# The second block's attention heads taken in pairs on halves of the TensorE array

## The chip, the cores and the metric

One core of one Trainium2 chip runs the whole program. The metric is the device time of one execution in microseconds; the times shown are of three runs of the kernel before, and one further execution was profiled.

## The reference, cut to what matters

Two transformer blocks run one after the other on 512 tokens of width 1024, in float32. The change lies in the attention branch of the second block: 8 heads of width 64, three dilated windows that are merged into one softmax over all 512 keys (a pair of query and key counts once for each window that holds it, so the logarithm of that count is added to the score; where it is zero, -1e30 is).

```
q, k, v, a, g = split(rmsnorm(x, g_mix) @ w_in_2)        # 8 heads of 64; conv branch of 512
q, k = partial_rotary(q), partial_rotary(k)
s = q @ k.T * 64 ** -0.5 + log(count)                    # per head, 512 x 512
o = softmax(s) @ v
u = silu(layernorm(depthwise_conv31(a * sigmoid(g))))
x = x + concat(o, u) @ w_out_2
```

## The kernel before, in words

Five engines run lists of instructions that the program writes out in order; each waits on semaphores. Large products are made three times in fp32r (high weights by high input, by low input, low weights by high input). ScalarE makes the high parts of the weights (`high_ahead`, L1235), GpSimd the low ones (`pool_low_to`, L2505).

In `token` the input is stationary and the weights move: four banks of 128 tokens by 512 columns, two input blocks of 128 a call, lines L715, L716 and L720 in the profile. The stage `qkv` has three such projections (c = 0, 1, 2 for q, k, v), each of four calls (g = 0, 2, 4, 6) of four tiles; `out` is the output projection.

Attention is plain fp32, and each such matmul is two records of the profile, as two passes of the moving operand; a transpose (L760, `transpose`) is one. After `qkv` a loop runs over the 8 heads (`tensor`, from L1093 on). For each, TensorE
- transposes the 16 blocks of 128x128 of the probabilities (L760), 4 into a bank; ScalarE copies each bank out (L1639),
- makes the next head's scores (`att_scores`, L1079): 4 matmuls of 512 columns, a full array with half of the stationary rows zero (`qz` holds the queries of even heads above zeros, of odd heads below zeros),
- makes the head's values (L1108): 16 matmuls, transposed probabilities stationary, 64 columns of v moving.

VectorE adds the band and takes the row maximum in one instruction (`maxima`, L2377, followed by reading the accumulator), scales it (L2379), ScalarE makes the exponentials with their sums (`exps`, L1610), and VectorE divides the values out of PSUM (L2394, L2397). Two heads on, the result is transposed (`turn_output`), split by ScalarE (L1278) and VectorE (L1747) into the high and low input of `out`.

VectorE also makes the depthwise convolution beside all this, 124 taps of 128x512 (`some_taps`, L2332, L2334) placed by hand; `rotate` (L2357 to L2362) is the rotary embedding of q or k, after which `turn_rotated` transposes it. After head 3 the convolution's result is transposed (`ct`), normalised over its width (VectorE, with a square root on ScalarE), after head 5 transposed back (`cn`); ScalarE applies Silu (L1261) and makes the high part (L1263), VectorE the low part (L1747).

PSUM has 8 banks; `take` hands out the next one of a named ring and makes TensorE wait until its last reader is done. Bank 7 holds the convolution's sum.

The first block has matmuls that use parts of the array. L841: 128 rows by 32 columns, quarter q = j % 4, two matmuls (i = 0, 1), thus four passes, in a row on one quarter before the next j. L860: 128 rows by 64 columns, halves taken in turn, 64 moving columns. L878: 64 rows by 128 columns, halves in turn, 63 moving columns. L871 is a full array with 64 moving columns beside them.

Of the kernel before, what the change touches and what calls it, by code (L numbers as in the profile page):

```python
# [6 lines left out]
F32 = mybir.dt.float32  # L7
# [148 lines left out]
def build(nc, io, out):  # L156
    with ExitStack() as ctx:
# [146 lines left out]
        qz = [part(aa, 8192 + 2048 * i, AT, S) for i in range(2)]  # L304
# [4 lines left out]
        probs2 = [part(aa, 19064 + 2048 * i, TT, S) for i in range(2)]  # L309
        r_diag, r_row = part(aa, 19064, TT, P), aa[:, 23160:23160 + S]  # L310
        rt = scr[:, 0:2, :].rearrange("p a b -> p (a b)").rearrange("p (n t h c) -> p n t h c", n=4, t=TT, h=H2)
        probT, o_tok = qk_tok[1], qk_tok[0]
# [23 lines left out]
        mx2 = [sm[:, i, 0:TT] for i in range(2)]  # L336
        den2 = [sm[:, 2 + i, 0:TT] for i in range(2)]
        rd2 = sm[:, 4, 0:TT]
# [63 lines left out]
        token_blocks("out", io["w_out_2"][0], 0, D, KD, (4, 6, 0, 2))  # L402
# [81 lines left out]
        H2I = [(h, i) for h in range(H2) for i in range(TT)]  # L484
# [22 lines left out]
        r_mm, at_s, at_v = products("att_products_done", "r_row", "scores", "values")  # L507
# [71 lines left out]
        qz_zero, up_zero = signal("qz_zero", 1), signal("upad_zero", 1)  # L579
# [6 lines left out]
        at_max, at_neg, at_p = (signal(n, H2I) for n in ("att_max", "att_neg", "att_p"))  # L586
        pT_out = signal("pT_out", H2I)
        o_out = signal("o_out", H2)
# [112 lines left out]
        def token(key, kt, hi, lo, ready, free, banks=(0, 1, 2, 3)):  # L701
# [7 lines left out]
            for t, b in enumerate(banks):  # L709
# [83 lines left out]
        def tensor():  # L793
# [281 lines left out]
            def att_scores(h):  # L1075
                for i in range(TT):
                    ps = take("misc", ("as", h, i), at_max[h, i])
                    pe.wait_ge(*k_out.all)
                    te.matmul(ps[:, :], qz[h % 2][:, h // 2, i * P:(i + 1) * P], kT[:, h // 2, :], start=True, stop=True).then_inc(*at_s.up((h, i)))  # L1079

            def turn_output(f):
                pe.wait_ge(*o_out[2 * f + 1])
                transpose(("o", f), [o_tok[:, t, f * P:(f + 1) * P] for t in range(TT)], o_ls[f])

            for c in range(3):
# [1609 lines left out]
```

## Time and profile before

| | us |
|---|---|
| median of 3 runs | 1599.09 |
| lowest, highest | 1596.44, 1599.93 |
| the profiled execution | 1599.26 |
| its span on the core | 1597.4 |
| TensorE busy | 1577.5 (99%) |
| VectorE, ScalarE, GpSimd busy | 749.3, 635.9, 684.7 |
| mean granted clock of TensorE | 0.992 |

The span runs from the program's first to its last profiled instruction; the execution's own time lies 1.86 us above it. Matmul records start where the hardware says and end by a model, so two records of one engine can overlap. Where matmuls follow one another, the difference of two starts is what one costs.

### The profile page before, as it was taken

To read this page: it belongs to the slowest core of one execution; us is meant where nothing else is said; L and a number is where in the kernel's file an instruction comes from. 1 tells how busy PE (TensorE), PEld (TensorE's weight loads), DVE (VectorE), ACT (ScalarE), POOL (GpSimd) and SP (SyncE) were. 2 spreads that over 40 slices of the span, in tenths; PEclk is the share of its full clock that TensorE was granted. 3 is DMA by queue.
4 is the path that set the end of the run, shared out by engine and by line. 5 is a ranking of instruction groups with operands and counts; after the bars stand their busy time and mean duration, and the time that the engine had idled before them with its cause. 6 is when DMAs were issued, how large, how long until landed. Compare 5 with 4: busy or idle time off the path is not lost.

```text
span 1597.4 us, 19154 instructions
## 1 busy us (share of the span) xinstructions
PE 1577.5 (99%) x7560; PEld 1292.4 (81%) x7560; DVE 749.3 (47%) x1331; ACT 635.9 (40%) x1144; POOL 684.7 (43%) x518
## 2 busy tenths in 40 slices
PE   8999999999999999999999999999999999999998
PEld 6888867788897888888888887778878888888886
DVE  5999424646676351233217899742442421012103
ACT  3543563453435332233323335672452443224322
POOL 1684233244544444544556363004314444444542
PEclk7999999999999999999999999999999999999999
DMA  8576522278534363333233342002203333233331
GB/s 313 134 113 152 133 80 80 66 225 287 198 100 126 106 187 110 99 93 106 92 120 117 114 118 81 1 14 87 85 27 93 105 92 106 93 93 100 98 102 70
DMA packets 221707, 180.31 MB, mean 113 GB/s; under 512 B 24233, under 2 KB 184361, under 8 KB 221489
## 3 DMA queue, kind: packets, MB, share of 16 engines
q1 hardware_dynamic: 214512, 167.00, 36.0%
q10 hardware_dynamic: 7104, 12.08, 2.3%
q8 instruction: 60, 0.98, 0.3%
q14 instruction: 31, 0.25, 0.1%
HBM read 172.49 MB, written 6.55 MB: 112 GB/s over the span
## 4 chain that ended last, share of the span: by engine, by line
PE 79%; ACT 2%; DVE 2%; POOL 0%; issue 0%; DVEq 0%; ACTq 0%
PE banks L633 13%; PE banks L634 13%; PE banks L639 13%; PE banks L715 9%; PE banks L720 9%; PE banks L716 9%; PE banks L760 2%; PE banks L743 1%; PE banks L745 1%; PE banks L744 1%; PE banks L1108 1%; PE banks L1079 1%; PE banks L1165 1%; PE banks L969 1%; PE banks L1151 0%; PE banks L1152 0%
## 5 line engine op out<-in xcount | busy, mean ns | idle before, releaser
L2505 POOL TENSOR_TENSOR w_lo<-raw,w_hi 128x512 fp32r<-128x512 f32 (+1 forms) x484 | 650.6, 1368 | 864.0 <-ACT w_hi L1235 863.2
L1235 ACT ACTIVATE w_hi<-raw 128x512 fp32r<-128x512 f32 (+1 forms) x484 | 276.0, 619 | 332.7 <-PE banks L720 255.9
L633 PE MATMUL banks<-h_hi,w_hi 128*128 128x512 f32 x936 | 367.0, 392 | 0.0
L634 PE MATMUL banks<-h_lo,w_hi 128*128 128x512 f32 x936 | 364.3, 389 | 0.0
L639 PE MATMUL banks<-h_hi,w_lo 128*128 128x512 f32 x936 | 250.2, 389 | 0.0
L633 PEld LDWEIGHTS banks<-h_hi,w_hi 128*128 128x128 f32 x936 | 175.7, 188 | 38.5 <-issue 2.4
L634 PEld LDWEIGHTS banks<-h_lo,w_hi 128*128 128x128 f32 x936 | 175.8, 188 | 36.6 <-issue 0.7
L639 PEld LDWEIGHTS banks<-h_hi,w_lo 128*128 128x128 f32 x936 | 175.7, 188 | 36.6
L2332 DVE SCALAR_TENSOR_TENSOR banks<-att_area,cols,banks 128x512 f32<-128x512 f32 x116 | 87.6, 755 | 3.9
L715 PE MATMUL banks<-w_hi,u_hi 128*128 128x512 f32 x224 | 87.1, 389 | 0.0
L716 PE MATMUL banks<-w_hi,u_lo 128*128 128x512 f32 x224 | 87.1, 389 | 0.0
L1846 DVE SCALAR_TENSOR_TENSOR x_tok<-banks,sm,x_tok 128x512 f32<-128x512 f32 x16 | 12.0, 749 | 150.3 <-PE banks L720 79.1
L2457 DVE TENSOR_TENSOR rel<-rel 128x512 f32<-128x512 f32 x32 | 23.1, 722 | 100.9 <-ACT rel L1724 100.9
L720 PE MATMUL banks<-w_lo,u_hi 128*128 128x512 f32 x224 | 69.0, 389 | 0.0
L715 PE MATMUL banks<-w_hi,h_hi 128*128 128x512 f32 x160 | 63.1, 395 | 0.0
L716 PE MATMUL banks<-w_hi,h_lo 128*128 128x512 f32 x160 | 62.3, 389 | 0.0
L1865 DVE TENSOR_TENSOR banks<-banks,grow 128x512 f32<-128x512 f32 x14 | 9.8, 697 | 99.8 <-PE banks L720 50.2
L715 PE MATMUL banks<-w_hi,act_hi 128*128 128x512 f32 x136 | 52.9, 389 | 0.0
L716 PE MATMUL banks<-w_hi,act_lo 128*128 128x512 f32 x136 | 52.9, 389 | 0.0
L2275 DVE TENSOR_SCALAR cv_t<-tmp_f,cols 128x512 f32<-128x512 f32 x22 | 12.0, 546 | 79.5 <-ACT tmp_f L1562 79.5
L720 PE MATMUL banks<-w_lo,h_hi 128*128 128x512 f32 x160 | 49.3, 389 | 0.0
L716 PEld LDWEIGHTS banks<-w_hi,u_lo 128*128 128x128 f32 x224 | 42.1, 188 | 8.8
(449 smaller groups left out, 2646.7 us busy)
## 6 DMA issues: line engine op xcount, KB each, us to landing
raw<-in_w_in SPq DMA_DIRECT2D x57, 512.0 KB, 4.4
raw<-in_w_ffn_up SPq DMA_DIRECT2D x44, 512.0 KB, 3.9
raw<-in_w_up SPq DMA_DIRECT2D x32, 512.0 KB, 4.0
raw<-in_w_down SPq DMA_DIRECT2D x32, 512.0 KB, 3.7
ada_ring<-in_w_ada SPq DMA_DIRECT2D x24, 512.0 KB, 5.8
raw<-in_w_ffn_down SPq DMA_DIRECT2D x20, 512.0 KB, 3.7
raw<-in_w_s_glu SPq DMA_DIRECT2D x16, 256.0 KB, 3.1
raw<-in_w_mlstm_down SPq DMA_DIRECT2D x8, 512.0 KB, 7.0
```

The costliest lines, as they stand in the source:

```text
L633: te.matmul(ps, wv[0][:, i, :], rh, start=(i == 0), stop=False)
L634: te.matmul(ps, wv[0][:, i, :], rl, start=False, stop=False)
L639: last = te.matmul(ps, wv[1][:, i, :], rh, start=False, stop=(i == kt - 1))
L715: te.matmul(bank[b][:, :], ah, wv[0][:, i, :], start=g == g_first and i == 0, stop=False)
L716: te.matmul(bank[b][:, :], al, wv[0][:, i, :], start=False, stop=False)
L720: last = te.matmul(bank[b][:, :], ah, wv[1][:, i, :], start=False, stop=g == g_last and i == gn - 1)
L743: te.matmul(bank[b][:, :], ah, wv[0][:, i, :], start=(g + i == 0), stop=False)
L760: last = te.transpose(ps[0:s_.shape[1], i * P:i * P + s_.shape[0]], s_, ident[0:s_.shape[0], 0:s_.shape[0]])
L1235: sc.activation(W_HI[SLOT[key]][:, part_], raw[:, RAW_SLOT[key], part_], ACT.Copy).then_inc(*hi_set.up((key, n_)))
L2332: dve.settle().scalar_tensor_tensor(acc, upad[:, f, j:j + S], w_, acc, ALU.mult, ALU.add).then_inc(*dve.step())
L2457: ve.tensor_tensor(sq, rl, rl, ALU.mult).then_inc(*u_sq.up(m))
L2505: gp_.tensor_tensor(W_LO[s_][:, part_], raw[:, RAW_SLOT[key], part_], W_HI[s_][:, part_].bitcast(F32), ALU.subtract).then_inc(*lo_made.up( ...
```

## The change: two heads side by side

- **Scores by row halves.** Both heads of a pair lie in one block of 128 rows of the transposed queries (`qT`, no zeros) and keys. Head 2p uses rows 0 to 63 of the array, head 2p+1 rows 64 to 127 (`tile_position=(64, 0)`), each into a bank of its own. The fills of zeros on GpSimd and four of ScalarE's eight copies of the queries fall away.
- **Values by column halves, turned round.** v is stationary (128 rows, 64 columns), the transposed probabilities move, 512 columns; head 2p writes partitions 0 to 63 of one bank, head 2p+1 64 to 127. The output comes out transposed, so that `turn_output` falls away.
- **Sums divided out once a pair.** `rd_rows` spreads the 8 columns of reciprocals over 64 partitions each by 8 matmuls against the identity; ScalarE copies that bank to `scr`, VectorE multiplies the values by it once a pair. The high part of `out`'s input is ScalarE's as before, the low part now GpSimd's (`values_lo`).
- **Order.** The loop runs over 4 pairs of 4 steps j: the next pair's scores of row block j, 8 transposes, the values of step j-1. q is turned after the k projection's third call, k after the first tile of v's second call; pair 0's scores stand after four tiles of the v projection. `ct` and `cn` move from the loop into `out`, whose calls now come in the order 0, 2, 4, 6.
- **Other engines.** The maxima take the scale with them (minimum of the negated scores), so that L2379 falls away. VectorE takes 2 of a pair's 8 copies of transposed probabilities. The taps are dealt out anew. The normalisation of the convolution stands behind the loop. ScalarE leaves the high weights of `out`'s second call for pair 3 (`high_ahead("qkv", 2, KD - 2)`).

```
-qz = [part(aa, 8192 + 2048 * i, AT, S) for i in range(2)]
+qT = part(aa, 8192, AT, S)
...
+probs4 = [[aa[:, at_ + S * i:at_ + S * (i + 1)] for i in range(TT)] for at_ in (19064, 21112, 10240)]
+probs4.append([grow[:, 0:S], grow[:, S:2 * S], aa[:, 12288:12288 + S], r_row])
...
-token_blocks("out", io["w_out_2"][0], 0, D, KD, (4, 6, 0, 2))
+token_blocks("out", io["w_out_2"][0], 0, D, KD)
...
+TURNED_BY_DVE = [(h, j) for h, j in H2I if h % 2 and j % 2]
...
+        if between:
+            between(t)
...
+    def att_scores(p_, i, which="score"):
+        for h in (2 * p_, 2 * p_ + 1):
+            r0 = 64 * (h % 2)
+            ps = take(which, ("as", h, i), at_max[h, i])
+            pe.wait_ge(*q_out.all)
+            pe.wait_ge(*k_out.all)
+            te.matmul(ps[:, :], qT[r0:r0 + 64, p_, i * P:(i + 1) * P], kT[r0:r0 + 64, p_, :], start=True, stop=True, tile_position=(r0, 0)).then_inc(*at_s.up((h, i)))
+    def turn_probs(p_, j):
+        for h in (2 * p_, 2 * p_ + 1):
+            pe.wait_ge(*at_p[h, TT - 1])
+            transpose(("p", h, j), [probs4[h % 4][i][:, j * P:(j + 1) * P] for i in range(TT)], pT_out[h, j], "turn")
+    def att_values(p_, j):
+        ps = take("value", ("av", p_), at_norm["normed", p_]) if j == 0 else bank[bank_at["av", p_]]
+        pe.wait_ge(*qkv_out.all)
+        for h in (2 * p_, 2 * p_ + 1):
+            r0 = 64 * (h % 2)
+            pe.wait_ge(*pT_out[h, j])
+            last = te.matmul(ps[r0:r0 + 64, :], v2[:, j, h * 64:(h + 1) * 64], probT[h % 2][:, j, :], start=(j == 0), stop=(j == TT - 1), tile_position=(0, r0))
+        last.then_inc(*at_v.up((p_, j)))
+    def rd_rows(p_):
+        ps = take("turn", ("rd", p_), rd_row_out[p_])
+        pe.wait_ge(*at_norm["rd", p_])
         for i in range(TT):
...
+            for h in (2 * p_, 2 * p_ + 1):
+                r0 = 64 * (h % 2)
+                last = te.matmul(ps[r0:r0 + 64, i * P:(i + 1) * P], att_rd(h, i).broadcast_to([P, 64]), ident[:, :], start=True, stop=True, tile_position=(0, r0))
+        last.then_inc(*at_r.up(p_))
...
+    BETWEEN = {}
+    BETWEEN[2, 2] = lambda t: turn_rotated(1) if t == 0 else att_scores(0, 0, "misc") if t == 3 else None
+    BETWEEN[2, 4] = lambda t: att_scores(0, t + 1, "misc") if t < 3 else None
...
+            token(("qkv", c, g), KD, h_hi, h_lo, h3_ready, lambda c, t: qkv_out[c, t], between=BETWEEN.get((c, g)))
+            if (c, g) == (1, 4):
                 turn_rotated(0)
...
+    ring.update(score=[0, 1, 2, 3], turn=[4, 5], value=[6])
+    turn.update(score=3, turn=1, value=0)
+    for p_ in range(AT):
         for j in range(TT):
...
+            if p_ + 1 < AT:
+                att_scores(p_ + 1, j)
+            turn_probs(p_, j)
+            if j > 0:
+                att_values(p_, j - 1)
+        rd_rows(p_)
+        att_values(p_, TT - 1)
...
+            token(("out", c, g), KD, h_hi, h_lo, cat_ready, lambda c, t: out_r[c, t], between=(lambda t: turn_conv() if t == 2 else None) if (c, g) == (0, 0) else None)
+            if (c, g) == (0, 2):
+                turn_conv_normed()
...
+    def exps(p_, i):
+        for h in (2 * p_, 2 * p_ + 1):
+            x = probs4[h % 4][i]
+            act.wait_ge(*at_max[h, i])
+            sc.activation(x, x, ACT.Exp, bias=att_mx(h, i), scale=-1.0, accum_out=att_den(h, i)).then_inc(*at_p.up((h, i)))
+    def probs_out(p_, j):
+        for h in (2 * p_, 2 * p_ + 1):
+            if (h, j) not in TURNED_BY_DVE:
+                act.wait_ge(*turned["p", h, j])
+                if p_ > 0:
+                    act.wait_ge(*at_v[p_ - 1, j])
+                sc.activation(probT[h % 2][:, j, :], ps_of(("p", h, j))[:, :], ACT.Copy).then_inc(*pT_act.up((h, j)))
+    def rd_row(p_):
...
+        sc.activation(scr[:, p_ % 2, :], ps_of(("rd", p_))[:, :], ACT.Copy).then_inc(*rd_row_out.up(p_))
+    def values_hi(p_):
+        act.wait_ge(*at_norm["normed", p_])
+        sc.activation(h_hi[:, p_, :], scr[:, p_ % 2, :], ACT.Copy).then_inc(*o_hs.up(p_))
...
+            if (c, g) == (2, KD - 2):
+                for i in range(TT):
+                    exps(0, i)
+            else:
+                high_ahead("qkv", c, g)
...
+    for p_ in range(AT):
         for j in range(TT):
...
+            probs_out(p_, j)
+            if p_ + 1 < AT:
+                exps(p_ + 1, j)
+            if j == 0 and p_ > 0:
+                values_hi(p_ - 1)
+            if j == 0 and p_ == AT - 1:
+                high_ahead("qkv", 2, KD - 2)
+        rd_row(p_)
+    values_hi(AT - 1)
+    for t in range(TT):
...
+    high_ahead("out", 0, 0)
+    act_root("cv", TT, 0, 5)
+    act.wait_ge(*o_ls.all)
+    for f in range(AT):
+        turn_biased("cn", f, h_hi[:, AT + f, :], col("cln_g", f), col("cln_b", f), ACT.Silu, cn_sv, cn_hs, cn_ls)
...
-    some_taps(28)
+    some_taps(15)
     rotate(0)
-    some_taps(12)
+    some_taps(22)
     rotate(1)
...
+    some_taps(7)
+    def maxima(p_, i):
+        for h in (2 * p_, 2 * p_ + 1):
+            if p_ >= 2:
+                dve.wait_ge(*turned["p", h - 4, TT - 1])
             dve.wait_ge(*at_s[h, i])
...
+            ve.tensor_tensor_reduce(probs4[h % 4][i], ps_of(("as", h, i))[:, :], band[:, i, :], -HD2 ** -0.5, -NEG, ALU.add, ALU.min, att_mx(h, i)).then_inc(*at_max.up((h, i)))
+    def probs_out(p_, j):
+        for h in (2 * p_, 2 * p_ + 1):
+            if (h, j) in TURNED_BY_DVE:
+                dve.wait_ge(*turned["p", h, j])
+                if p_ > 0:
+                    dve.wait_ge(*at_v[p_ - 1, j])
+                ve.tensor_copy(probT[h % 2][:, j, :], ps_of(("p", h, j))[:, :]).then_inc(*pT_dve.up((h, j)))
+    def reciprocals(p_):
+        dve.wait_ge(*at_p[2 * p_ + 1, TT - 1])
+        ve.reciprocal(att_rd(2 * p_, 0, 2 * TT), att_den(2 * p_, 0, 2 * TT)).then_inc(*at_norm.up(("rd", p_)))
+    def normalise(p_):
+        dve.wait_ge(*at_v[p_, TT - 1])
+        dve.wait_ge(*rd_row_out[p_])
+        ve.tensor_tensor(scr[:, p_ % 2, :], ps_of(("av", p_))[:, :], scr[:, p_ % 2, :], ALU.mult).then_inc(*at_norm.up(("normed", p_)))
+    for i in range(TT):
+        maxima(0, i)
+        some_taps(1)
+    reciprocals(0)
+    some_taps(4)
+    for p_ in range(AT):
+        for j in range(TT):
+            if p_ + 1 < AT:
+                maxima(p_ + 1, j)
+            probs_out(p_, j)
+            some_taps(2 if j == TT - 1 or p_ == AT - 1 else 1)
+        if p_ == AT - 1:
+            some_taps(AT * CW)
+        normalise(p_)
+        if p_ + 1 < AT:
+            reciprocals(p_ + 1)
+    for t in range(TT):
...
-    pool_low_to(INDEX["qkv", 0, 0])
-    pool.wait_ge(*lo_made[("qkv", 0, 0), 1])
-    gp_.memset(qz[0][64:P, :, :], 0.0).then_inc(*pool.step())
-    pool.settle().memset(qz[1][0:64, :, :], 0.0).then_inc(*qz_zero.up())
+    def values_lo(p_):
+        pool.wait_ge(*o_hs[p_])
+        gp_.tensor_tensor(h_lo[:, p_, :], scr[:, p_ % 2, :], h_hi[:, p_, :].bitcast(F32), ALU.subtract).then_inc(*o_ls.up(p_))
+    pool_low_to(INDEX["out", 0, 0])
+    for p_ in range(AT - 1):
+        values_lo(p_)
+    pool_low_to(INDEX["out", 0, 2])
+    values_lo(AT - 1)
```

How the instructions stand on TensorE at the end of the v projection's third call, first before, then in the change. `att_area` is the buffer that holds queries, keys, values and probabilities; `w_hi`, `w_lo`, `h_hi`, `h_lo` are the weights' and input's parts. L715, L716 and L720 of before are L729, L730 and L734 of the change.

```order
L720 MATMUL banks<-w_lo,h_hi 128x512 x2
L1079 MATMUL banks<-att_area 128x512 x4
L715 MATMUL banks<-w_hi,h_hi 128x512
L716 MATMUL banks<-w_hi,h_lo 128x512
L715 MATMUL banks<-w_hi,h_hi 128x512
```

```order
L734 MATMUL banks<-w_lo,h_hi 128x512 x2
L1097 MATMUL banks<-att_area 128x512 x2
L729 MATMUL banks<-w_hi,h_hi 128x512
L730 MATMUL banks<-w_hi,h_lo 128x512
L729 MATMUL banks<-w_hi,h_hi 128x512
L730 MATMUL banks<-w_hi,h_lo 128x512
L734 MATMUL banks<-w_lo,h_hi 128x512 x2
L1097 MATMUL banks<-att_area 128x512 x2
```

The one block of head 0's four scores has become four places with two scores each, one tile of the projection between them.

In the loop on TensorE, the first two heads of before, then the first pair of the change (L760 and L776 are transposes, L1097 scores, L1108 and L1110 values, L1119 the spread reciprocals):

```order
L760 MATMUL banks<-ident,att_area 128x128 x16
L1079 MATMUL banks<-att_area 128x512 x4
L1108 MATMUL banks<-att_area 128x64 x16
L760 MATMUL banks<-ident,att_area 128x128 x16
L1079 MATMUL banks<-att_area 128x512 x4
L1108 MATMUL banks<-att_area 128x64 x16
```

```order
L1097 MATMUL banks<-att_area 128x512 x2
L776 MATMUL banks<-ident,att_area 128x128 x8
L1097 MATMUL banks<-att_area 128x512 x2
L776 MATMUL banks<-ident,att_area 128x128 x8
L1110 MATMUL banks<-att_area 64x512 x2
L1097 MATMUL banks<-att_area 128x512 x2
L776 MATMUL banks<-ident,att_area 128x128 x8
L1110 MATMUL banks<-att_area 64x512 x2
L1097 MATMUL banks<-att_area 128x512 x2
L776 MATMUL banks<-ident,att_area 128x128 x8
L1110 MATMUL banks<-att_area 64x512 x2
L1119 MATMUL banks<-ident,sm 64x128 x8
```

Blocks of 4 and 16 have become groups of 2 and 8, and the kind of matmul now changes at almost every row; a last L1110 x2 of the pair follows.

On ScalarE in the loop, from the copies of the v projection on (L1621, L1677), before and in the change; L1639 and L1650 copy transposed probabilities, L1610 and L1642 are exponentials, L1656 copies the spread reciprocals:

```order
L1621 ACTIVATE att_area<-banks,sm 128x512 x4
L1639 ACTIVATE att_area<-banks 128x512 x4
L1610 ACTIVATE att_area,sm<-att_area,sm 128x512 x4
L1639 ACTIVATE att_area<-banks 128x512 x4
L1610 ACTIVATE att_area,sm<-att_area,sm 128x512 x4
```

```order
L1677 ACTIVATE att_area<-banks,sm 128x512 x4
L1650 ACTIVATE att_area<-banks 128x512 x2
L1642 ACTIVATE att_area,sm<-att_area,sm 128x512
L1642 ACTIVATE grow,sm<-grow,sm 128x512
L1650 ACTIVATE att_area<-banks 128x512
L1642 ACTIVATE att_area,sm<-att_area,sm 128x512
L1642 ACTIVATE grow,sm<-grow,sm 128x512
L1650 ACTIVATE att_area<-banks 128x512 x2
L1642 ACTIVATE att_area,sm<-att_area,sm 128x512 x2
L1650 ACTIVATE att_area<-banks 128x512
L1642 ACTIVATE att_area,sm<-att_area,sm 128x512 x2
L1656 ACTIVATE scr<-banks 128x512
```

Copies and exponentials alternate in ones and twos, so each waits for a step of its own on TensorE or VectorE.

## Rows read from the trace of the kernel before

**Rows 1.** The page: busy time, share and instructions; the chain that ended last.

```profile
PE 1577.5 (99%) x7560; PEld 1292.4 (81%) x7560; DVE 749.3 (47%) x1331; ACT 635.9 (40%) x1144; POOL 684.7 (43%) x518
...
PE 79%; ACT 2%; DVE 2%; POOL 0%; issue 0%; DVEq 0%; ACTq 0%
```

**Rows 2.** Busy time per engine over the loop: start:end, us, engines, granted clock, DMA.

```profile
997.66:1071.89 74.23, 72.42 (x485) 57.50 (x484) 46.39 (x138) 54.23 (x111) 2.49 (x2) 1.00 0.00 1
```

**Rows 3.** Timeline of TensorE, loop's start and end: start, us, engine, line, form, count.

```profile
997.66 1.91 PE L760 MATMUL banks<-ident,att_area 128*128 128x128 f32 x16
999.41 3.60 PE L1079 MATMUL banks<-att_area 128*128 128x512 f32 x8
1002.85 3.68 PE L1108 MATMUL banks<-att_area 128*128 128x64 f32 x32
...
1071.89 0.48 PE L715 MATMUL banks<-w_hi,h_hi 128*128 128x512 f32 x1
```

**Rows 4.** Timeline of TensorE, first block, where parts of the array are used.

```profile
92.83 0.34 PE L841 MATMUL banks<-s5a,grow 128*32 128x128 f32 x4
...
92.83 2.03 PE L841 MATMUL banks<-s5a,grow 128*32 128x128 f32 x64
...
120.28 3.95 PE L860 MATMUL banks<-usys,s5a 128*64 128x64 f32 x128
124.16 0.50 PE L633 MATMUL banks<-h_hi,w_hi 128*128 128x512 f32 x1
...
151.50 3.68 PE L871 MATMUL banks<-usys,s5a 128*128 128x64 f32 x32
155.10 3.79 PE L878 MATMUL banks<-s5a 64*128 64x63 f32 x64
...
155.10 0.33 PE L878 MATMUL banks<-s5a 64*128 64x63 f32 x2
```

**Rows 5.** Timeline of VectorE: the rotation of q, then one maximum and its scaling.

```profile
958.48 1.31 DVE L2357 TENSOR_TENSOR scr<-att_area 128x256 f32<-128x256 f32 x1
...
1001.79 0.68 DVE L2377 CUSTOM_DVE_ANT_0 att_area<-banks,att_area 128x512 f32<-128x512 f32 x1
1002.39 0.08 DVE L2377 DVE_READ_ACCUMULATOR2_ANT sm<- 128x1 f32 x1
1002.51 0.15 DVE L2379 TENSOR_SCALAR sm<-sm 128x1 f32<-128x1 f32 x1
```

**Rows 6.** Groups by line over the loop, VectorE: busy us, mean ns, idle before.

```profile
L2332 DVE SCALAR_TENSOR_TENSOR banks<-att_area,cols,banks 128x512 f32<-128x512 f32 x14 | 10.6, 754 | 0.4
L2397 DVE TENSOR_TENSOR att_area<-banks,sm 128x256 f32<-128x256 f32 x7 | 3.0, 425 | 9.9 <-PE banks L1108 9.8
```

**Rows 7.** Timelines around `out`: VectorE's low part, TensorE's last turned output.

```profile
1055.23 0.69 DVE L1747 SCALAR_TENSOR_TENSOR h_lo<-scr,h_hi 128x512 fp32r<-128x512 f32 x1 [1.43 <-ACT h_hi L1263]
...
1082.91 0.60 PE L760 MATMUL banks<-ident,att_area 128*128 128x128 f32 x4
```

**Rows 8.** Timeline of ScalarE: the last k tile, two exponentials, a head's copies, Silu, high part.

```profile
968.34 0.69 ACT L1621 ACTIVATE att_area<-banks,sm 128x512 f32<-128x512 f32 x1 [0.67 <-PE banks L720]
...
1001.90 0.72 ACT L1610 ACTIVATE att_area<-att_area,sm 128x512 f32<-128x512 f32 x1 [1.41 <-DVE sm L2379]
...
1002.70 0.72 ACT L1610 ACTIVATE att_area<-att_area,sm 128x512 f32<-128x512 f32 x1
...
1007.00 2.07 ACT L1639 ACTIVATE att_area<-banks 128x512 f32<-128x512 f32 x4 [1.91 <-PE banks L760]
...
1053.75 0.78 ACT L1261 ACTIVATE scr<-banks,cols 128x512 f32<-128x512 f32 x1 [0.93 <-PE banks L760]
1054.56 0.63 ACT L1263 ACTIVATE h_hi<-scr 128x512 fp32r<-128x512 f32 x1
```

**Rows 9.** Timeline of TensorE, first scores, inside the v projection.

```profile
988.77 3.59 PE L1079 MATMUL banks<-att_area 128*128 128x512 f32 x8
...
992.43 0.40 PE L716 MATMUL banks<-w_hi,h_lo 128*128 128x512 f32 x1
```

More of the change, by code:

```diff
@@ L585, in build @@
         q_out, k_out = signal("q_out", AT), signal("k_out", AT)
[L586 to L588 removed]
+        at_max, at_p = (signal(n, H2I) for n in ("att_max", "att_p"))
+        pT_act = signal("pT_out_by_act", [k_ for k_ in H2I if k_ not in TURNED_BY_DVE])
+        pT_dve = signal("pT_out_by_dve", TURNED_BY_DVE)
+        pT_out = {k_: (pT_dve if k_ in TURNED_BY_DVE else pT_act)[k_] for k_ in H2I}
+        at_norm = signal("att_rd_and_normed", [(n, p_) for p_ in range(AT) for n in ("rd", "normed")])
+        rd_row_out = signal("rd_row_out", AT)
         o_hs, o_ls = signal("o_hi_set", AT), signal("o_lo_set", AT)
@@ L699, in feature_pair_high, with token @@
                 last.then_inc(*gemm.up(key))
-        def token(key, kt, hi, lo, ready, free, banks=(0, 1, 2, 3)):
+        def token(key, kt, hi, lo, ready, free, banks=(0, 1, 2, 3), between=None):
             stage, c, g = key
@@ L1085, in tensor, with turn_conv_normed @@
+            def turn_conv_normed():
+                pe.wait_ge(*cn_set.all)
+                for f in range(AT):
+                    transpose(("cn", f), [c_tok[:, t, f * P:(f + 1) * P] for t in range(TT)], cn_sv[f], "turn")
+            BETWEEN = {}
+            BETWEEN[2, 2] = lambda t: turn_rotated(1) if t == 0 else att_scores(0, 0, "misc") if t == 3 else None
+            BETWEEN[2, 4] = lambda t: att_scores(0, t + 1, "misc") if t < 3 else None
             for c in range(3):
                 for g in range(0, KD, 2):
-                    token(("qkv", c, g), KD, h_hi, h_lo, h3_ready, lambda c, t: qkv_out[c, t])
@@ L1622, in scalar @@
                     if (c, g) == (2, 0):
-                        act.wait_ge(*qz_zero.all)
-                        for f in range(AT):
-                            act.wait_ge(*turned["rot", 0, f])
-                            b = ps_of(("rot", 0, f))
-                            sc.activation(qz[0][0:64, f, :], b[0:64, :], ACT.Copy).then_inc(*act.step())
-                            sc.activation(qz[1][64:P, f, :], b[64:P, :], ACT.Copy).then_inc(*q_out.up(f))
-                    if (c, g) == (2, 2):
                         for f in range(AT):
@@ new lines, in vector @@
+            reciprocals(0)
[11 more added lines that the diff above has]
+                    reciprocals(p_ + 1)
+            for t in range(TT):
+                dve.wait_ge(*ct_out[t])
+                ve.bn_stats(stats[:, t, :], c_tok[:, t, :]).then_inc(*dve.step())
@@ new lines, in vector @@
+            dve.settle()
+            for t in range(TT):
+                ve.bn_aggr(mv[:, t, :], stats[:, t, :]).then_inc(*dve.step())
+            variance("cv", 0, TT, 5, EPS, False)
+            row_inverse("cv", 0, TT, 5)
+            dve.settle()
+            for t in range(TT):
+                ve.tensor_scalar(c_tok[:, t, :], c_tok[:, t, :], mv[:, t, 0:1], sm[:, 6, t:t + 1], ALU.subtract, ALU.mult).then_inc(*cn_set.up(t))
+            for f in range(AT):
+                low_part(cn_hs, f, h_lo[:, AT + f, :], scr[:, f % NSCR, :], 1.0, h_hi[:, AT + f, :], cn_ls)
```

141 lines of the change are left out of this document (25 added, 116 removed).

## The prediction

> **What bounds the kernel.** The page's first part comes first: TensorE is busy for 99% of the span and carries 79% of the chain that ended last, every other engine stays under half [rows 1]. So the change is read as TensorE's own time, and then as waits that it lays on TensorE. The busy time by windows says the same of the stretch that is rebuilt, the loop over the heads: 74.23 us from the first transposed probabilities to the first matmul of `out`, TensorE busy for 72.42, ScalarE for 54.23, VectorE for 46.39, GpSimd for 2.49, DMA idle, granted clock 1.00, which is the 2.4 GHz level [rows 2]. The timeline shows what a head costs, by differences of starts: 16 transposes 1.75 us, 4 scores 3.44; 16 value matmuls take 3.68 to the end of the last record, 3.51 to where the next work can start [rows 3]. That is 0.109 us a transpose, 0.86 us a score (two passes of 512 columns, 0.43 each) and 0.22 us a value matmul.
>
> Two things stand out in it. A score of 64 contracted rows takes as long as one of 128, since half of its rows are zeros. And a value matmul moves 64 columns, an eighth of a score's 512, but costs a quarter of one: its time is not the moving columns. L871, a full array with 64 moving columns, shows the same, 0.11 us a pass [rows 4].
>
> **Do halves run side by side?** The first block says so. L860 works on column halves with 64 moving columns: 128 passes in 3.95 us, 0.03 us each. One after the other, at the rate of a score (0.43 x 64/512 = 0.054 us a pass), they would take 6.9. L841 works on quarters with 128 columns (0.107 us a pass): 64 passes in 2.03 us where a row of them would take 6.9; four of them fill 0.34 us, hardly more than one. For row halves, which the scores use, the rows say less: L878 starts two passes together (two fill 0.33 us, again hardly more than one), and 64 matmuls take 3.79 us, but at 63 columns that is no proof of doubled streaming. So two scores, or two value matmuls, cost between 0.86 us (side by side) and 1.72 (one after the other). I take 0.86, by L860 and L841, the rows nearest in kind.
>
> **Price of a change of array shape.** L871's 32 passes from 151.50 at 0.11 us would let the next start at 155.01; L878 starts at 155.10, 0.09 later [rows 4]. The first fp32r matmul after L860 lasts 0.50 us instead of 0.39, another 0.11. With 512 columns nothing like these rows exists. I take 0.12 us a change, between 0.09 and 0.15, and 0.30 us for a visit out of a projection and back.
>
> **The change, part by part.**
>
> *Loop.* A pair costs TensorE 4 score groups (3.44), 32 transposes (3.49), 4 value groups (3.44) and 8 spreading matmuls side by side (8 x 0.107 = 0.86): 11.23 us. Four pairs, less pair 0's scores, which are made earlier: 41.5. The shape changes 11 times in each of three pairs and 6 times in the last: 39 x 0.12 = 4.7.
>
> Does anything else take longer? VectorE per pair: 8 maxima at 0.70 (0.60 to the read of the sum and 0.1 behind it, as the scaling goes [rows 5]), 5 taps at 0.79 (0.754 and the step between), two copies and one multiplication of 512 columns at 0.62 (between 0.42, 256 columns, and 0.69 [rows 6, 7]), a reciprocal 0.2: 11.6 us. ScalarE: 8 exponentials at 0.80, 6 copies at 0.52 [rows 8], two more at 0.55: 10.6 us. TensorE, with its changes, 12.5. So TensorE stays the longest, with little to spare. Behind `normalise`, which waits for the last values and ScalarE's copy of the reciprocals, stand on VectorE the next maxima; behind ScalarE's copies stand the exponentials that the next pair's transposes need. The transposes have only two banks. I take 2 us of waits, between 0 and 5. Loop: 41.5 + 4.7 + 2.0 = 48.2, against 74.2: **-26.0**.
>
> *v projection.* Before, 4 scores took 988.77 to 992.20 (the next start less 0.23): 3.43 us [rows 9]. Now 4 visits of 0.86 + 0.30 = 4.6: **+1.2** (0.8 to 1.8). They need q and k rotated in time. The q rotation starts at 958.48 with no idle time ahead of it, behind 28 taps [rows 5]; 13 taps fewer put it at 948.2. TensorE asks for it a call before the k projection's end, which was at 968.3 [rows 8]; a call is 24 matmuls at 0.227, 5.4 us, so that is at 962.9, with 10 us to spare. These 2 us of transposes push k's end to 970.3; VectorE is there by then (4.7 us of rotation and 22 taps from 948.2), rotates by 973.4, and TensorE asks a call and a tile on, at 977.1. Cost nothing; the cover is those 3.7 us, and what is lost beyond them is paid by TensorE in full.
>
> *`out`.* The 32 transposes of `ct` and `cn` leave the loop and stand here: 3.5 us. They had seven banks and others' work between; now they have two. The third `ct` group waits for ScalarE's first copy: 0.5. For `cn` the third and fourth group wait for a Silu each (0.78 + 0.63 between two [rows 8]): 1.3; then `out`'s third call needs the second high and low part (0.63, and 0.69 [rows 7]): 0.9. With 0.3 for entering and leaving: **+6.5**, between 3.7 (no waits) and 10 (the normalisation some 3 us late; I see it under 1 us ahead of TensorE). The last pair's low part goes through VectorE, ScalarE and GpSimd, but is asked for only by the second call, 7 us into `out`.
>
> *Last turned output.* Four transposes inside `out` go [rows 7]: **-0.4**. The zero fills on GpSimd and the copies of queries by halves lay beside TensorE's work: 0. `out`'s weights come in another order on SP's queue, the same blocks and bytes, with DMA idle in the loop: 0. GpSimd now has the values' low parts ahead of the low weights of `out`'s second call, asked for 7 us into `out`, and ScalarE the four Silus (1.4 us each) ahead of the high weights of the fourth, asked for a call after the Silus' first two results: both lie beside TensorE's calls of 5.4 us, 0; without that cover each us late is a us lost, which the 10 above takes in.
>
> Sum: -26.0 + 1.2 + 6.5 - 0.4 = **-18.7**. The profiled execution took 1599.26 us, span 1597.4, and lies 0.17 above the median, so 1599.3 - 18.7 = 1580.6; I say **1581**. With all bounds at one end 1574 or 1589.
>
> **Rivals.**
>
> *The helpers bound the loop.* VectorE and ScalarE have 11.6 and 10.6 us a pair of work and hand over to one another four times a pair; a hand-over cost VectorE 9.8 us over 7 heads before, when it waited for values [rows 6]. If each step loses 0.7 us, a pair takes 14.4 instead of 12.5, three pairs 5.7 to 6.6 more: 1587. For it: two banks, strict order on both engines. Against: half the steps have a maximum ready early.
>
> *Passes strictly in order.* Each fp32 matmul is two passes. If a pass could not start before one that stands ahead of it in the program, the second pass of head 2p would hold head 2p+1's first, and a lone pair would cost 3 x 0.43 = 1.29 us. 28 chains of pairs x 0.43 = 12.0: 1593. Against: L841 has four passes in a row on one quarter; in order, its 16 chains would take 16 x 3 x 0.107 = 5.1 us, and the row shows 2.03 [rows 4]. The Trainium skill, "TensorE: Matmul & The Clock Gate", part 3 on packing small matmuls, states just this order for matmuls, in starts and ends alike. The trace speaks against it for passes on different parts of the array, so it keeps a small chance.
>
> *Halves one after the other, slower.* At 512 columns the two streams may not run together, the row halves above all. The place is L1097 and L1110, 32 groups, with the 4 groups of spread reciprocals 36, each 0.86 more: +31, hence +12.3: 1611. The point from which it decides: 18.7 / 36 = 0.52 us, so a pair of more than 1.38 us makes the kernel slower. For it: no row here streams 512 columns on halves. Against: L860's rate.
>
> *It does not take hold.* Were k late, TensorE would stand in the v projection, one us for each us; with 3.7 us to spare it would have to be over 20 late to eat the gain, near 1599.
>
> **How the numbers follow.** About 0.2% (3.2 us) is what a measurement of this kernel can tell from no change. Forecast 0.72 (its own range 1574 to 1589), helpers 0.12, passes in order 0.05, halves in turn 0.07, not taking hold or costs that cancel it 0.04. Faster: 0.72 + 0.12 + 0.05 = 0.89; same 0.04; slower 0.07. The range from 1575 to 1592 holds nearly all of the forecast's share and the helpers' case, some 0.82; it leaves out the halves in turn and half of the rest.
>
> **What would show it.** In the profile after: L1097 and L1110 records in twos that start together, 0.43 us to the next two; between shapes 0.1 us; the loop 48 us from the first L1097 after the v projection to the first L729 of `out`; TensorE's idle time there under 5 us; 3 to 4 us of waits around the two L776 x16 in `out`, ended by ScalarE and VectorE. Wrong would be: starts 0.43 us apart within a group (in order or in turn), or TensorE waiting at each step for L1642, L1650 or a maximum (helpers), or a wait ahead of the scores in the v projection.

## The result

| | us |
|---|---|
| before, median of 5 runs beside those of after | 1599.93 (1596.44 to 1601.46) |
| after, median of 5 runs | 1592.18 (1591.56 to 1595.91) |
| ratio, with its 95% interval | 0.9956 (0.9945 to 0.9967) |
| after, profiled execution | 1592.18, span 1590.0 |
| TensorE busy in it, mean granted clock | 1563.3 (98%), 0.987 |

The kernel is faster, by 7.8 us where the forecast said 18.7; the time lies 0.2 us above the range. In the profile, the spans differ by 7.4 us (1597.4 and 1590.0). TensorE's busy time fell by 14.2 us and the span by half of that, so some of the gain turned into idle time of TensorE. The page of after, the rows that answer to [rows 1]:

```profile
PE 1563.3 (98%) x7416; PEld 1263.7 (79%) x7416; DVE 747.0 (47%) x1295; ACT 627.5 (39%) x1134; POOL 679.9 (43%) x520
...
PE 80%; DVE 2%; ACT 2%; POOL 0%; issue 0%; DVEq 0%; ACTq 0%
```

The stretches of after, busy time by engine with the granted clock behind the five engines: the loop, answering to [rows 2], then `out` up to the first product of the cross-attention queries (`xq`), then the first `xq` products.

```profile
998.85:1047.79 48.94, 48.31 (x306) 24.32 (x305) 39.57 (x86) 35.50 (x82) 6.29 (x5) 1.00 0.04 11
1047.79:1107.60 59.81, 51.44 (x242) 42.05 (x241) 21.56 (x41) 22.19 (x36) 21.60 (x17) 0.96 0.23 71
1106.50:1113.20 6.70, 5.60 (x14) 4.33 (x15) 2.84 (x5) 0.00 (x0) 0.00 (x0) 0.50 0.00 0
```

The loop came out as forecast: 48.94 us against 48.2, TensorE busy for all but 0.6 of it. `out` did not: 59.81 us with 8.4 idle, where the same stretch took 45.90 before (1071.89 to 1117.79). Behind it the clock stands at half, 1.2 GHz.

**The loop** in the timeline of TensorE (start, us, engine, line, form, count), to be held against [rows 3]:

```profile
1005.08 1.09 PE L776 MATMUL banks<-ident,att_area 128*128 128x128 f32 x8
1006.11 1.08 PE L1110 MATMUL banks<-att_area 128*64 128x512 f32 x4
1007.12 1.13 PE L1097 MATMUL banks<-att_area 64*128 64x512 f32 x4
1008.17 1.09 PE L776 MATMUL banks<-ident,att_area 128*128 128x128 f32 x8
1009.20 1.08 PE L1110 MATMUL banks<-att_area 128*64 128x512 f32 x4
1010.11 1.04 PE L1119 MATMUL banks<-ident,sm 128*64 128x128 f32 x16
```

Differences of starts give the price of a group with the way into the next shape, to 0.01 us: values 1.01 us, scores 1.06, 8 transposes 1.02. One after the other, four passes of 0.43 would take 1.72 us, so the halves run side by side. Two times 0.43 is 0.86; what is left for the changes of shape is 0.15 in a group of values, 0.20 in a group of scores and, beside 8 x 0.109 us, 0.15 in the transposes. The scores' price in the v projection comes from the distance of their visits there, 2.65 us, less a tile of 1.36: 1.29 us.

```profile
982.81 1.13 PE L1097 MATMUL banks<-att_area 64*128 64x512 f32 x4
...
985.46 1.13 PE L1097 MATMUL banks<-att_area 64*128 64x512 f32 x4
```

**Where TensorE waits** from the first scores to the end of `out` (waiting line, awaited line, us in total, times, longest):

```profile
PE banks L647 <- DVE x_tok L1887: 5.2, 1, 5.2
PE banks L776 <- ACT scr L1293: 2.4, 2, 1.8
PE banks L776 <- ACT att_area L1650: 0.6, 2, 0.4
PE banks L729 <- DVE h_lo L1794: 0.5, 1, 0.5
PE banks L776 <- ACT att_area L1695: 0.3, 1, 0.3
```

The first row is the surprise. It is one wait, at the seam of `out` and `xq`. TensorE's timeline there:

```profile
1100.50 1.91 PE L776 MATMUL banks<-ident,x_tok 128*128 128x128 f32 x16
1107.60 0.80 PE L647 MATMUL banks<-x_hi,w_hi 128*128 128x512 f32 x1 [5.20 <-DVE x_tok L1887]
1108.19 0.63 PE L648 MATMUL banks<-x_lo,w_hi 128*128 128x512 f32 x1
```

And VectorE's in the same stretch:

```profile
1101.85 2.73 DVE L1794 SCALAR_TENSOR_TENSOR x_lo<-banks,cols,x_hi 128x512 fp32r<-128x512 f32 x4 [22.23 <-ACT x_hi L1310]
1104.50 2.46 DVE L1905 BATCH_NORM_STATS2 stats<-x_tok 128x6 f32<-128x512 f32 x4
1106.87 2.47 DVE L1887 TENSOR_TENSOR x_tok<-x_tok,banks 128x512 f32<-128x512 f32 x4
```

L1887 adds `out`'s results to the residual stream and thereby frees the banks that `xq` wants. Four low parts (L1794) and four statistics (L1905) stand ahead of it in VectorE's list, and the low parts wait for ScalarE, which waits for the 16 transposes of `x_tok` that TensorE makes last in `out`. So VectorE is idle for 22 us and then has 5 us of work to do while TensorE stands.

Why there: the program sends the first four transposes of the new sum (`turn_sums("h4", 0, ...)` on TensorE, four `turn_plain("h4", ...)` on ScalarE) when it reaches call `(c, g) == (1, 6)` of `out`. The lines are the same before and after. But before, `out`'s calls came in the order 4, 6, 0, 2, and (1, 6) was the second of the four calls of c = 1; with 0, 2, 4, 6 it is the last. Two calls, 10.9 us, that covered this chain are gone.

### The profile page after: what moved, and what is told of

Read it like the earlier page. It is cut to its first block, busy times and chain, and to the rows that moved or that the text cites. A ratio compares the mean times of both kernels' runs of the same rounds, so it can differ in the third digit from the quotient of the medians.

```text
span 1590.0 us, 18803 instructions
## 1 busy us (share of the span) xinstructions
PE 1563.3 (98%) x7416; PEld 1263.7 (79%) x7416; DVE 747.0 (47%) x1295; ACT 627.5 (39%) x1134; POOL 679.9 (43%) x520
## 4 chain that ended last, share of the span: by engine, by line
PE 80%; DVE 2%; ACT 2%; POOL 0%; issue 0%; DVEq 0%; ACTq 0%
PE banks L647 13%; PE banks L648 13%; PE banks L653 13%; PE banks L729 9%; PE banks L730 9%; PE banks L734 9%; PE banks L776 3%; PE banks L759 1%; PE banks L760 1%; PE banks L761 1%; PE banks L1097 1%; PE banks L1110 1%; PE banks L1197 1%; PE banks L985 1%; PE banks L1183 0%; PE banks L1184 0%
## 5 line engine op out<-in xcount | busy, mean ns | idle before, releaser
L2379 DVE SCALAR_TENSOR_TENSOR banks<-att_area,cols,banks 128x512 f32<-128x512 f32 x116 | 87.5, 754 | 3.3
L729 PE MATMUL banks<-w_hi,u_hi 128*128 128x512 f32 x224 | 87.1, 389 | 0.0
L730 PE MATMUL banks<-w_hi,u_lo 128*128 128x512 f32 x224 | 87.1, 389 | 0.0
L734 PE MATMUL banks<-w_lo,u_hi 128*128 128x512 f32 x224 | 69.0, 389 | 0.0
L729 PE MATMUL banks<-w_hi,h_hi 128*128 128x512 f32 x160 | 63.8, 398 | 0.5 <-DVE h_lo L1794 0.5
L730 PE MATMUL banks<-w_hi,h_lo 128*128 128x512 f32 x160 | 62.8, 393 | 0.0
L729 PE MATMUL banks<-w_hi,act_hi 128*128 128x512 f32 x136 | 52.9, 389 | 0.0
L730 PE MATMUL banks<-w_hi,act_lo 128*128 128x512 f32 x136 | 52.9, 389 | 0.0
L734 PE MATMUL banks<-w_lo,h_hi 128*128 128x512 f32 x160 | 49.5, 390 | 0.0
L734 PEld LDWEIGHTS banks<-w_lo,u_hi 128*128 128x128 f32 x224 | 42.0, 188 | 8.8
```

What stands on the lines that cost most here:

```text
L729: te.matmul(bank[b][:, :], ah, wv[0][:, i, :], start=g == g_first and i == 0, stop=False)
L730: te.matmul(bank[b][:, :], al, wv[0][:, i, :], start=False, stop=False)
L734: last = te.matmul(bank[b][:, :], ah, wv[1][:, i, :], start=False, stop=g == g_last and i == gn - 1)
L2379: dve.settle().scalar_tensor_tensor(acc, upad[:, f, j:j + S], w_, acc, ALU.mult, ALU.add).then_inc(*dve.step())
```

## The experiments

Theory at the start: the shortfall is that condition; the loop's gain is real and lies in both halves. Rival: the waits of the convolution's chain in `out`, or a loss of the halves elsewhere.

**1. The sums after the second call.** In `tensor` and on ScalarE:

```diff
-                    if (c, g) == (1, 6):
+                    if (c, g) == (1, 2):
```

> The change, with the transposes of the first half of the sums (turn_sums) and ScalarE's copies of them back behind the second call of the output projection's second half. Theory A (the 5.2 us wait and the half clock behind it come from that block hanging on g == 6, which the new call order made the last call): the wait of L647 on L1887 goes, no half clock near 1106, 8 us less than the change: 1584, ratio to before 0.990. Rival B (VectorE is late there because the convolution's normalisation now lies in the output projection): the wait stays in another place, at most 2 us less, 1590.

Measured: 1583.27 us (1582.03 to 1583.72), ratio 0.9895 (0.988 to 0.991), span 1581.6; 8.9 below after. The same seam in the trace, by windows: `out` up to `xq`, then 6.70 us of `xq`.

```profile
1047.54:1101.95 54.41, 51.40 (x243) 42.21 (x241) 22.97 (x42) 22.08 (x36) 21.59 (x17) 0.97 0.24 72
1101.95:1108.65 6.70, 6.70 (x39) 5.82 (x38) 3.30 (x5) 3.32 (x5) 0.00 (x0) 1.00 0.17 52
```

`out` is 5.4 us shorter, TensorE has no idle time behind it and the clock is at 2.4 GHz. VectorE now makes the low parts between its two sets of additions:

```profile
1090.63 2.73 DVE L1794 SCALAR_TENSOR_TENSOR x_lo<-banks,cols,x_hi 128x512 fp32r<-128x512 f32 x4 [11.35 <-ACT x_hi L1310]
1093.27 2.46 DVE L1905 BATCH_NORM_STATS2 stats<-x_tok 128x6 f32<-128x512 f32 x4
1098.07 0.69 DVE L1887 TENSOR_TENSOR x_tok<-x_tok,banks 128x512 f32<-128x512 f32 x1 [2.33 <-PE banks L734]
```

The wait is the cause: with the slow passes behind it, it is worth 8.0 (5.2 and 2.8) of the 8.4 us between the two spans.

**2. The same fault put into the kernel before.** The kernel before with `(1, 6)` replaced by `(1, 2)`, which is the last call in its order.

> The kernel before, with the same block moved the other way: behind its last call of the second half (g == 2 in its order 4, 6, 0, 2). Theory A: a wait of some 5 us ahead of the cross attention's queries, half clock for some 6 us behind it, 8 us slower than before: 1607. Rival B: before has no convolution work there, so VectorE is in time, within 2 us of before.

Measured: 1606.08 us, ratio 1.0043 (1.0028 to 1.0059), 7.0 above before. TensorE's timeline shows the same wait within a hundredth, with records of 0.63 us (half clock) behind it; to the next products it takes 6.60 us where before took 4.39, 2.2 more:

```profile
1115.57 1.91 PE L760 MATMUL banks<-ident,x_tok 128*128 128x128 f32 x16
1122.67 0.79 PE L633 MATMUL banks<-x_hi,w_hi 128*128 128x512 f32 x1 [5.19 <-DVE x_tok L1840]
1123.26 0.63 PE L634 MATMUL banks<-x_lo,w_hi 128*128 128x512 f32 x1
```

So the loss has nothing to do with the heads: it belongs to the order of the calls.

**3. Scores on the full array**, on top of the first experiment:

```diff
-te.matmul(ps[:, :], qT[r0:r0 + 64, p_, i * P:(i + 1) * P], kT[r0:r0 + 64, p_, :], ..., tile_position=(r0, 0))
+te.matmul(ps[:, :], qT[:, p_, i * P:(i + 1) * P], kT[:, p_, :], ...)
```

> e1 with the 32 score matmuls on the full array (all 128 rows contract, so a score sums over both heads of the pair; the rest is unchanged). If row halves run side by side at 512 columns: 16 groups cost 0.86 us more each and save one change of shape of some 0.17, 11 us slower than e1, 1595. If they run in turn or in the order of their passes (rival): 3 us slower to 3 us faster than e1.

This kernel leaves the two heads of a pair unseparated, so only its time is read. Measured: 1594.99 us, ratio 0.9967 (0.9954 to 0.998), 11.7 above the first experiment; the spans of the two profiled executions differ by 9.2. From the loop's first transpose to `out` the traces say 55.00 against 47.88 us, and in the v projection the visits lie 3.10 us apart instead of 2.65, 1.8 for four. TensorE's timeline:

```profile
1007.28 1.98 PE L1097 MATMUL banks<-att_area 128*128 128x512 f32 x4
1009.10 1.04 PE L776 MATMUL banks<-ident,att_area 128*128 128x128 f32 x8
1010.07 1.08 PE L1110 MATMUL banks<-att_area 128*64 128x512 f32 x4
```

A group takes 1.82 us, which is 1.72 and 0.10, instead of 1.06, and the transposes behind it 0.97 instead of 1.02. The change of shape that falls away between the two is thus worth 0.15: 0.10 in the scores and 0.05 in the transposes.

**4. Silu's table loaded early.** In after, the load stands behind ScalarE's wait for the transposed `cn` and delays the first Silu; on top of the first experiment, the wait for `o_ls` moves ahead of the square root, so that nothing stands between it and the first Silu:

```diff
+            act.wait_ge(*o_ls.all)
             act_root("cv", TT, 0, 5)
-            act.wait_ge(*o_ls.all)
```

> e1 with ScalarE's wait for the values' low parts ahead of the square root instead of ahead of the Silus. Theory: in the change the Silu table's load (1.28 us) starts only when the transposed block is there, since two waits stand ahead of it, and lies on the chain TensorE, Silu, high part, low part that the third call waits for; with the wait moved it lies ahead: 1.3 us less wait and less half clock, 1 to 2.5 us faster than e1, 1582. Rival: the load waits for the block in any case; no difference.

Measured: 1582.96 us (1581.29 to 1584.89), ratio 0.9893 (0.9876 to 0.9909): not to be told from the first experiment by the times. ScalarE's timeline of this kernel and then that of the first experiment:

```profile
1059.05 1.28 ACT L1272 ACT_TABLE_LOAD   x1 [0.95 <-DVE sm L1819]
1060.34 0.20 ACT L1272 ACTIVATE sm<-sm 128x4 f32<-128x4 f32 x1
1060.57 1.28 ACT L1293 ACT_TABLE_LOAD   x1
1064.05 0.78 ACT L1293 ACTIVATE scr<-banks,cols 128x512 f32<-128x512 f32 x1 [2.20 <-PE banks L776]
```

```profile
1055.90 1.28 ACT L1272 ACT_TABLE_LOAD   x1
...
1061.59 1.28 ACT L1293 ACT_TABLE_LOAD   x1 [4.18 <-PE banks L776]
1062.88 0.78 ACT L1293 ACTIVATE scr<-banks,cols 128x512 f32<-128x512 f32 x1
```

Silu's load did move ahead of the wait, and TensorE's first wait for Silu falls from 1.77 to 0.43 us. The load of the square root's table (L1272) now stands behind a wait instead, 0.95 us idle; `cn`'s transposes start about 0.3 us late for it. `out` is 52.39 us long instead of 54.41, and the clock stays at 1.00 where the first experiment has 0.52 to 0.57 from 1065.0 to 1068.8. Only about half of these 2.0 us is the load's. Experiment 3 has the load late and the same two waits for Silu as the first, and its clock stayed at 1.00:

```profile
1073.88 0.65 PE L776 MATMUL banks<-ident,att_area 128*128 128x128 f32 x4 [1.77 <-ACT scr L1293]
1075.21 0.66 PE L776 MATMUL banks<-ident,att_area 128*128 128x128 f32 x4 [0.68 <-ACT scr L1293]
1076.64 0.47 PE L729 MATMUL banks<-w_hi,h_hi 128*128 128x512 f32 x1 [0.78 <-DVE h_lo L1794]
```

Its `out` takes 53.46 us, so the early load is worth 1.1 us and the clock the other 0.9; that the edit itself keeps the clock up is not shown. This profiled execution lost 2.2 us in the program's first 200 us, far from the change, so only the stretch behind shows the gain; the times alone leave it open.

**5. Values on the full array**, on top of the first experiment:

```diff
-last = te.matmul(ps[r0:r0 + 64, :], v2[:, j, h * 64:(h + 1) * 64], probT[h % 2][:, j, :], ..., tile_position=(0, r0))
+last = te.matmul(ps[:, :], v2[:, j, p_ * P:(p_ + 1) * P], probT[h % 2][:, j, :], ...)
```

> The first experiment's kernel (sums after the second call), with the values on the full array: the stationary block holds v of both heads (128 columns), each head's probabilities stream through it alone, and both land in the same 128 rows of the bank; each output row then holds the sum over both heads' products. Theory A (half arrays stream side by side, and this is where the values' gain comes from): a group of 4 passes takes 4 x 0.43 = 1.72 us instead of 0.86, 16 groups, so +13.8, less a change of shape between transposes and values that falls away (16 x about 0.1 = 1.6): about +12, 1595 us, ratio 0.998, and the step of a value group 1.8 us by starts. Rival B (what counts is that 512 columns move instead of 64, and the halves give little): the step stays near 1.0 us and the time within 3 us of the first experiment's 1583.

This kernel, too, leaves the heads of a pair unseparated. Measured: 1596.7 us, ratio 0.9981 (0.9972 to 0.9991), 13.4 above the first experiment. From the first transpose to `out` 59.84 us against 47.88, +12.0. TensorE's timeline:

```profile
1010.71 1.09 PE L776 MATMUL banks<-ident,att_area 128*128 128x128 f32 x8
1011.64 1.88 PE L1110 MATMUL banks<-att_area 128*128 128x512 f32 x4
1013.45 1.09 PE L1119 MATMUL banks<-ident,sm 128*64 128x128 f32 x16
```

A group takes 1.81 us instead of 1.01. Undone singly on top of the first experiment, the two halves cost 11.7 and 13.4 us.

**6. The convolution's chain ahead**, on top of the fourth: `some_taps(7)` becomes 11, `some_taps(4)` goes ahead of `reciprocals(0)`, and in `out`

```diff
+OUT_BETWEEN = {(0, 0): lambda t: turn_conv() if t == 0 else None, (0, 2): lambda t: turn_conv_normed(t - 1) if t % 2 else None}
...
-between=(lambda t: turn_conv() if t == 2 else None) if (c, g) == (0, 0) else None
+between=OUT_BETWEEN.get((c, g))
```

> The fourth experiment's kernel (sums after the second call, Silu's table early) with the convolution's chain moved ahead: 4 taps more before the first maxima, 4 taps before instead of behind the first reciprocals, ct transposed after the first instead of the third tile of out's first call, cn in two halves after the second and the fourth tile of its second call. Theory A (TensorE's waits in out are the chain taps, ct, normalisation, Silu, which starts too late): the waits of 1.1 us for Silu and 0.8 for the low part fall under 0.6 together; less 0.3 for one more visit: about 1 us faster than the fourth experiment, 1.5 to 4 faster than the first, 1579 to 1582, ratio 0.988. Rival B (the transposes' two banks or ScalarE's four Silus of 1.4 us set the pace wherever the chain starts): waits of 2 us stay, time as the fourth experiment.

Measured: 1579.74 us (1579.42 to 1581.29), ratio 0.9884 (0.9869 to 0.9899), 3.2 below the fourth; the intervals of the two ratios overlap, so the gain rests on the traces. The waits of `out` have gone but for the copies of `ct`; TensorE's waits from 960 to 1120:

```profile
PE banks L776 <- ACT att_area L1650: 0.6, 2, 0.4
PE banks L776 <- ACT att_area L1672: 0.5, 1, 0.5
PE banks L776 <- ACT att_area L1695: 0.3, 1, 0.3
```

`out` is 49.87 us, 2.5 less than in the fourth; of these the listed waits are 1.9. The rest, and the difference to the 3.2 us of the times, was not traced further. The edit did two things at once. The first two groups of `cn` now start 10.9 us into `out` instead of 13.6, and two tiles of the projection lie between them and the last two groups, time in which ScalarE empties their banks. Either can have ended the two waits for a bank, so for a chain in one piece rival B is not excluded.

**7. Pair 0's scores behind the value projection**, on top of the first: the calls of `att_scores` leave `BETWEEN` for a loop behind the projection, and `exps(0, i)` stands behind ScalarE's copies of v.

> The first experiment's kernel with the third part of the change undone: pair 0's scores stand in a row behind the value projection instead of between its tiles, and ScalarE's exponentials of pair 0 behind its copies of v. Theory A (the visits of 1.285 us buy the softmax of pair 0, which is hidden behind the projection): the four visits give back 5.1 us, but then 8 maxima of 0.70 with 4 taps of 0.79 among them (8.8 us) and two exponentials (about 2 with the hand-over) stand ahead of the first transposes, with pair 1's first scores (1.06) among them: +4.7 us in sum, 1588 (1586 to 1592), and TensorE idle 6 to 8 us there. Rival B (the visits only cost): 3.5 instead of 5.1 us, 1.5 us faster, 1582.

Measured: 1589.41 us (1587.94 to 1589.83), ratio 0.9941 (0.9926 to 0.9956), 6.1 above the first. TensorE's timeline, where pair 0's 16 passes and pair 1's first 4 share a row:

```profile
994.46 7.66 PE L1097 MATMUL banks<-att_area 64*128 64x512 f32 x20
1002.86 1.36 PE L776 MATMUL banks<-ident,att_area 128*128 128x128 f32 x8 [0.75 <-ACT att_area L1643]
```

The 20 passes, 4.5 us of work, are stretched by the maxima. From the projection's end to the first transposes it takes 8.4 us; in the first experiment pair 1's scores alone, 1.06 us, stand in this place. The difference, 7.3, less the 5.1 us that the four visits give back, is 2.2. The loop behind is longer by 2.1 as well (49.96 against 47.88 from its first transpose); its second step has waits of 0.3 and 0.4 us for ScalarE and VectorE, so the late softmax seems to be carried on. With 0.6 in `out` (55.04 us) that gives 4.9 of the 6.1 us. This is near the expected 4.7 in part by luck, as the expectation put all of it ahead of the first transposes. The idle time there is 3.9 us, 8.4 less 4.5 of passes, and not 6 to 8; only 0.75 is listed as such and 0.3 stands inside the row, since the modelled ends of the records fill the other gaps. So theory A holds and B falls: the visits cost 1.7 us and buy more.

**8. Scores by twos**, on top of the sixth:

```diff
-                    if p_ + 1 < AT:
+                    if p_ + 1 < AT and j % 2 == 0:
                         att_scores(p_ + 1, j)
+                        att_scores(p_ + 1, j + 1)
```

> The sixth experiment's kernel with the loop's scores of two row blocks in a row: in each pair's steps 0 and 2 the scores of steps j and j+1, none in steps 1 and 3. Theory A (what a score group takes beyond 0.86 us, 0.20 in the trace, is paid once on the way into the shape and once on the way out): 8 score passes in a row take 1.92 us by starts instead of 2 x 1.06, less about 0.05 where values now meet transposes; 6 such doubles: about 1 us faster than the sixth experiment, if no wait for the score banks comes in. Rival B (row halves stream slower by themselves, 0.53 instead of 0.43 us a pair of passes): 8 passes take 2.12 us and nothing is gained. Rival C (the banks or VectorE's maxima come too late): waits of over 0.3 us ahead of L1097, slower than the sixth.

Measured: 1579.46 us (1579.13 to 1579.59), ratio 0.988 (0.9865 to 0.9895): the sixth's time. TensorE's timeline, and its waits:

```profile
1003.98 1.99 PE L1097 MATMUL banks<-att_area 64*128 64x512 f32 x8
1005.90 1.09 PE L776 MATMUL banks<-ident,att_area 128*128 128x128 f32 x8
```

```profile
PE banks L776 <- ACT att_area L1651: 1.4, 5, 0.4
```

Eight passes take 1.92 us, 4 x 0.43 and 0.20 once: theory A on the price, and B falls. No wait stands ahead of L1097, where C put it. But the transposes now follow each other more closely than ScalarE empties their two banks, and their waits grow from 0.6 to 1.4 us. From the loop's first scores to `out` it is 48.85 us against 48.94: what the shape gave (six times 0.20), the banks took for the larger part, and the expected 1 us did not come. Kernels 6 and 8 are the fastest of the study, 12.4 and 12.7 us below after.

## Why the prediction missed

**The step that failed** is the line "`out`'s weights come in another order on SP's queue, the same blocks and bytes, with DMA idle in the loop: 0". It looked at what the order does to transfers, and not at what the program hangs on a call's number. Reordering the calls moved no row by itself, but `(1, 6)` became the last call, and the chain of transposes, ScalarE's high parts and VectorE's low parts lost the two calls that had covered it. Its price in the traces: 5.2 us of waiting, and `xq`'s first stretch (to its next products) 7.15 us instead of 4.39, since its passes run at half clock: 8.0 together. The first experiment measures 8.9 by the times. Without this wait, the time is 1583.3, 2.3 above the forecast and inside the range.

**The other terms**, each against what the traces of before and after show:

| term | forecast | measured |
|---|---|---|
| loop | -26.0 | -25.3 |
| scores in the v projection | +1.2 | +1.7 |
| `out` with the last turned output | +6.1 | +13.9, of it 5.2 the wait above |
| `xq` behind, at half clock | 0 | +2.8 |
| sum | -18.7 | -6.9, spans -7.4 |

The 0.5 us between the sum and the spans lies ahead of the loop.

- *Loop*: right within 0.7 us by luck, as two errors cancel. 39 changes of shape cost 6.8 us (48.94 less 41.5 of work and 0.6 of waits), 0.17 each where I took 0.12; the waits were 0.6 where I took 2.0. The Trainium skill, "TensorEngine Tiling (Array Packing)", Key Properties, says that switching the tiling mode drains the array. Experiments 3 and 8 agree that a change costs time: 0.15 us less where one falls away, and 0.20 saved for each two score groups put together.
- *Halves side by side*: shown by experiments 3 and 5. L841 and L860 [rows 4] were the right rows to go by.
- *v projection*: mis-sized. A visit costs 0.43 us above its work, not 0.30: 5.1 us for four, against 3.43 before [rows 9]. q and k were in time, as forecast.
- *`out`*: apart from the seam it is 54.41 us in the first experiment, +8.5 for +6.1. The waits are 3.0 us there (0.25 for `ct`, 1.77 and 0.67 for Silu, 0.32 for the low part), near the 2.7 forecast, but for another reason: the load of Silu's table stood behind the wait, and with it out of the way the 1.77 is 0.43 (experiment 4). TensorE also ran at half clock for 3 us there, worth 0.9 by the `out` of experiment 3. The forecast had no price for the load or the clock. What remains, about 1 us in experiment 3 where 0.3 was forecast, goes to entering and leaving the blocks of transposes. The normalisation was in time, as forecast: VectorE is done with it at 1060.61 in after and `cn`'s transposes start at 1061.15.

**The rivals.** *Helpers bound the loop*: no, two waits of 0.6 us in sum. *Passes strictly in order*: no; in order a group of scores would start its last pass late and take 1.29 us before any change of shape, and it takes 0.86. (The forecast priced this with 28 pairs; with the four in the v projection there are 32, 13.8 us and not 12.0.) In the trace the records of a group start two by two, 6 to 7 ns apart, with 0.53 us between the twos, so the second head's first pass starts ahead of the first head's second. The Trainium skill, "TensorE: Matmul & The Clock Gate", part 3, states that the starts and ends of matmuls keep the program's order. For whole matmuls this trace agrees, as the two of a group begin, and begin their last passes, 6 to 7 ns apart; the rival carried that order over to single passes, and those do not keep it. *Halves one after the other*: no, that is what experiments 3 and 5 look like. *Not taking hold*: no. The rival that was missing is a wait outside the rebuilt code.

## What to carry to other kernels

When a change reorders calls, search the program for every condition that names a call's number, on every engine, and ask which call it is now: what hung on "the second of four" may hang on the last, with no cover behind it. The list of each engine's instructions tells this too, if it is read to the end of the next stage and not only where work was moved. A wait of several microseconds on TensorE is to be priced with the slow passes that follow it, here 2.8 us on top of 5.2, and 2.2 in experiment 2. And small groups of different shapes pay at each seam, 0.15 to 0.20 us with 512 columns: putting like beside like helps only as far as the banks in between allow.

## What the runs showed of the hardware

- Matmuls of 512 columns on two row halves, or two column halves, of the array stream side by side: a group of four fp32 passes takes 1.01 to 1.06 us with its changes of shape, against 1.81 and 1.82 on the full array (experiments 5 and 3). Of two groups of scores in a row the second adds 0.86 (experiment 8).
- A change of shape is paid at both ends: 0.53 us between passes' starts instead of 0.43 on the way in and on the way out of the row halves (a group's 1.06 in after), while eight passes in a row pay it once (1.92, experiment 8).
- After a wait of 5.2 us the granted clock stood at 0.50 from 1106.5 to 1113.2 in after, and experiment 2 shows the same half-speed records. Waits of 1.8 and 0.7 us close together do not settle it: after them the clock stood at about 0.5 for some 3 us in after and in the first experiment, and stayed at 1.00 in experiments 3 and 5, where these waits were the same.
- A load of ScalarE's table can stand behind a wait of the instruction that needs it: 4.18 us idle, then 1.28 us of load. A wait moved ahead of the instruction before let it run early, but put the load of that instruction behind a wait: 0.95 us idle (experiment 4).
